# A two-block transformer kernel: the first modulation computed by column blocks, and the router's work moved into the output stage with one choice for all tokens

### What does this kernel compute?

```python
cond = jax.nn.silu(c)
mod = cond @ w_ada[l] + b_ada[l]                                  # 1024 x 6144
sh_m, sc_m, g_m, sh_f, sc_f, g_f = jnp.split(mod[:, None, :], 6, axis=-1)
h = _rms(x, norm_mix[l]) * (1.0 + sc_m) + sh_m
proj = h @ w_in[l]                                                # kv, q, ... from h
...
x = x + g_m * (mixed @ w_out[l])                                  # the output stage
h = _rms(x, norm_ffn[l]) * (1.0 + sc_f) + sh_f
x = x + g_f * _moe(h, w_router[l], b_router[l], w_gu[l], b_gu[l], w_dn[l], b_dn[l])
```

### Which lines change?

Two edits are made together.

**First modulation.** `w_ada` for shift and scale comes as eight column blocks of 256 columns by all 1024 rows: even blocks hold the shift, odd ones the scale, of two channel tiles. For each block DVE adds seven of the eight row tiles (seven operations 256 wide), and PE adds the eighth with products one column wide and the column sum (`pe_ada_columns`). So shift and scale of tiles 0 and 1 are there after blocks 0 and 1. The scaling, the modulation and the products of kv are interleaved with the later blocks; kv runs tiles 0 to 3, then PE takes blocks 6 and 7, then kv runs tiles 4 to 7. The kv chunk is asked for between blocks 5 and 6. The narrow weights and `rel_bias` are asked for by SP after the last block, no longer by ACT, and the bias rows they feed come after kv. ACT now asks for three transfers and then turns to `cond`.

**Router.** h of the second norm is written as rs * (x * gain) + shift, with rs a number per token. So `x * gain` is taken tile by tile in the output stage: ACT writes it to `hT`, PE multiplies it with `w_router` and turns it to token rows (`pe_router_tile`), while DVE adds up the squares (`dve_sum_squares`). Ahead of the eight `out` tiles stand `dve_router_rows` and `pe_router_rows`, which make the shift as a row and its product with `w_router`. After the last tile only small work is left: rs per token (4 numbers a lane), four operations 1024 wide on the token rows, four on the logits, and one choice for all 512 tokens at once (`dve_top_experts`). The token rows are stored in four transfers. The gates are made after the pick for expert 0 (`dve_gates`), and the bias sum (`pe_bias_sum`, rounded operands, one pass) is moved behind the first half of expert 0, with its eight additions on DVE.

The core of the diff:

```diff
-        for k in range(DK):
-            plan_ada(0, k)
-        plan_columns("kv", w_in, C_KV, 256, (S["dense"], DENSE["kv"] + 2))
+        for j in range(DK):
+            if j == 6:
+                plan_columns("kv", w_in, C_KV, 256, (S["dense"], DENSE["kv"] + 2))
+            plan_ada_columns(j)
...
+        def pe_ada_columns(pe, j):
+
+            w, arrived = ada_chunk(j)
+            pe.wait_ge(*arrived)
+            pe.wait_ge(S["cond"], 1)
+            if j % 2 == 0 and j >= 4:
+                pe.wait_ge(S["mod"], j - 2)
+            bank = psum[4 - j // 2 % 2]
+            for c in range(2):
+                at = DK * (j % 2) + 2 * (j // 2) + c
+                cols = slice(c * P, (c + 1) * P)
+                mm(pe, bank[:, at:at + 1], [(w[:, k, cols], cond[:, k:k + 1]) for k in range(ADA_K, DK)], stop=False)
+                if c == 0:
+                    pe.wait_ge(S["ada"], j + 1)
+                ins = pe.matmul(bank[:, at:at + 1], ada_sum[j % 2][:, cols], ones[:, 0:1], start=False, stop=True)
+            ins.then_inc(S["mod_mm"], 1)
...
         def pe_input(pe):
             pe.wait_ge(S["con_in"], 16)
+            pe_ada_columns(pe, 0)
             pe.wait_ge(S["x_in"], 16)
             for k in range(DK):
-                if k >= 5:
-                    pe.wait_ge(S["xT"], k - 4)
-                turn(pe, psum[k % 5], [x_tok[:, t, k * P:(k + 1) * P] for t in range(TT)], ident).then_inc(S["x_turn"], 1)
+                if k >= 3:
+                    pe.wait_ge(S["xT"], k - 2)
+                turn(pe, psum[k % 3], [x_tok[:, t, k * P:(k + 1) * P] for t in range(TT)], ident).then_inc(S["x_turn"], 1)
                 if k:
                     pe_square(pe, k - 1, ones, psum[5], start=k == 1, stop=False)
+                if k in (3, 5):
+                    pe_ada_columns(pe, k // 2)
             pe_square(pe, DK - 1, ones, psum[5], start=False)
-            pe_modulation(pe, 0, ada_first)
+            for j in range(3, 6):
+                pe_ada_columns(pe, j)
...
+        def dve_ada_columns(dve, j):
+            w, arrived = ada_chunk(j)
+            o = ada_sum[j % 2]
+            dve.wait_ge(*arrived)
...
+            dve.tensor_scalar(o, w[:, 0, :], cond[:, 0:1], None, ALU.mult).then_inc(*dstep.up())
+            for k in range(1, ADA_K):
+                dve.wait_ge(*dstep.now())
+                dve.scalar_tensor_tensor(out=o, in0=w[:, k, :], scalar=cond[:, k:k + 1], in1=o, op0=ALU.mult, op1=ALU.add
+                                         ).then_inc(*(dstep.up() if k < ADA_K - 1 else (S["ada"], 1)))
...
         def dve_input(dve):
-            for k in range(DK - 1):
-                dve_ada(dve, 0, k, ada_first)
+            dve.wait_ge(S["vec_in"], 16)
+            dve.tensor_copy(ada_bias[:, 0:DK], V("b_ada", 0, DK)).then_inc(*dstep.up())
+            dve.tensor_scalar(ada_bias[:, DK:2 * DK], V("b_ada", DK, DK), 1.0, None, ALU.add).then_inc(*dstep.up())
+            dve.wait_ge(S["cond"], 1)
+            for j in range(4):
+                dve_ada_columns(dve, j)
+            dve_mod_columns(dve, 0)
             y = dve_rsqrt(dve, RS["x"], SQ["x"] + DK, psum[5][:, :], D, EPS)
-            dve_ada(dve, 0, DK - 1, ada_first)
-            dve.wait_ge(S["vec_in"], 16)
-            dve_modulation(dve, 0)
-            dve.wait_ge(S["mod"], 1)
-            dve.tensor_scalar(one_plus[:, :], mod[:, 8:16], 1.0, None, ALU.add).then_inc(*dstep.up())
-            dve.wait_ge(*dstep.now())
-            dve_scale_x(dve, "norm_mix", y, S["h_raw"])
-
-        def dve_scale_x(dve, gain, y, done):
-            for k in range(DK):
+            dve_ada_columns(dve, 4)
+            dve_scale_x(dve, "norm_mix", y, S["h_raw"], 0, 4)
+            dve_mod_columns(dve, 1)
+            dve_ada_columns(dve, 5)
+            dve_scale_x(dve, "norm_mix", y, S["h_raw"], 4, DK)
+            dve_mod_columns(dve, 2)
+            for j in range(6, DK):
+                dve_ada_columns(dve, j)
+            dve_mod_columns(dve, 3)
...
             pe.wait_ge(S["mix"], 16)
+            pe_router_rows(pe)
             for tile in range(DK):
                 pe_dense(pe, "out", tile // 2, tile % 2, lambda k: mixedT[:, k, :])
                 if tile:
-                    pe_square(pe, SQ["x1"] + tile - 1, ones, psum[5], start=tile == 1, stop=False)
-            pe_square(pe, SQ["x1"] + DK - 1, ones, psum[5], start=False)
+                    pe_router_tile(pe, tile - 1)
+            pe_router_sums(pe)
+            pe_router_tile(pe, DK - 1)
...
+            act_router_load(act)
+            act.wait_ge(S["sh_dup"], 4)
+            for q in range(2):
+                act.wait_ge(S["sh_turn"], q + 1)
+                act.activation(sh_row[:, 512 * q:512 * q + 512], psum[3 + q][:, :], ACT.Copy, scale=1.0).then_inc(S["sh_row"], 1)
             for tile in range(DK):
                 act.wait_ge(S["x1"], tile + 1)
                 act_square(act, SQ["x1"] + tile, xT[:, tile, :])
-            act_rsqrt(act, RS["x1"])
+                act.activation(hT[:, tile, :], xT[:, tile, :], ACT.Copy, scale=gain_f[:, tile:tile + 1]).then_inc(S["hf"], 1)
+                if tile:
+                    act_router_tile(act, tile - 1)
...
-            dve.wait_ge(S["mod"], 3)
+            dve.wait_ge(S["mod"], DK + 2)
+            dve_router_rows(dve)
             for tile in range(DK):
+                if tile:
+                    dve_sum_squares(dve, tile - 1)
...
+        def pe_router_tile(pe, k):
+
+            pe.wait_ge(S["hf"], k + 1)
+            for t in range(TT):
+                ins = pe.matmul(psum[0][:, t * E:(t + 1) * E], hT[:, k, t * P:(t + 1) * P], w_router[:, k, :],
+                                start=k == 0 and t == 0, stop=k == DK - 1 and t == TT - 1)
+            if k == DK - 1:
+                ins.then_inc(S["log_mm"], 1)
+            if k == 1:
+                pe.wait_ge(S["c_row"], 1)
+            if k >= 2:
+                pe.wait_ge(S["hd_copy"], k - 1)
+            turn(pe, psum[2 - k % 2], [hT[:, k, t * P:(t + 1) * P] for t in range(TT)], ident).then_inc(S["hd_turn"], 1)
...
         def act_router(act):
             for i in range(2):
                 act.dma_start(b_raw[E * i:E * i + E, :], io["b_gu"][0]).then_inc(S["b_w_in"], 16)
-            act.dma_start(b_dn, io["b_dn"][0]).then_inc(S["b_w_in"], 16)
-            act_modulate(act, S["hf_raw"], S["hf"], 3)
-            for n in range(8):
-                t, i = divmod(n, 2)
-                act.wait_ge(S["hd_turn"], n + 1)
-                act.activation(h_tok[:, t, 512 * i:512 * i + 512], psum[1 + n % 4][:, :], ACT.Copy, scale=1.0
-                               ).then_inc(S["hd_copy"], 1)
-            act.wait_ge(S["hd_copy"], 8)
-            act.dma_start(h_dram.rearrange("(t p) d -> p t d", p=P), h_tok).then_inc(S["h_out"], 16)
+            for i in range(3):
+                act.dma_start(b_dn_raw[E * i:E * i + E, :], io["b_dn"][0]).then_inc(S["b_dn_in"], 16)
+            act.wait_ge(S["rs_v"], RS["x1"] + 1)
+            act.activation(rs_col[:, 1, :], var_col, ACT.Sqrt).then_inc(S["rs_y"], 1)
+            act_router_tile(act, DK - 1)
             for t in range(TT):
-                act.wait_ge(S["top_sub"], t + 1)
-                act.activation(route_b, route_b, ACT.Exp).then_inc(S["top_exp"], 1)
+                act.wait_ge(S["h_row"], t + 1)
+                act.dma_start(h_dram[t * P:(t + 1) * P, :], h_tok[:, t, :]).then_inc(S["h_out"], 16)
+            act.wait_ge(S["top_sub"], 1)
+            act.activation(gate_e, gate_e, ACT.Exp).then_inc(S["top_exp"], 1)
+            act.wait_ge(S["b_dn_in"], 48)
+            act.activation(b_dn_3, b_dn_raw, ACT.Copy).then_inc(S["b_w_hi"], 1)
             act.wait_ge(S["b_w_raw"], 1)
             act.activation(b_w, b_raw, ACT.Copy).then_inc(S["b_w_hi"], 1)
...
+            dve.wait_ge(S["hd_copy"], DK)
+            dve.wait_ge(S["sh_row"], 2)
+            for t in range(TT):
+                dve.scalar_tensor_tensor(out=h_tok[:, t, :], in0=h_tok[:, t, :], scalar=y[:, t:t + 1], in1=sh_row,
+                                         op0=ALU.mult, op1=ALU.add).then_inc(S["h_row"], 1)
             dve.wait_ge(S["log_mm"], 1)
-            dve.tensor_tensor(logits, psum[0][:, 0:TT * E].rearrange("p (a b) -> p a b", a=TT),
-                              V("b_router", 0, E).unsqueeze(1).to_broadcast([P, TT, E]), ALU.add).then_inc(*dstep.up())
+            dve.wait_ge(S["c_row"], 1)
             for t in range(TT):
...
+                dve.scalar_tensor_tensor(out=logits[:, t, :], in0=psum[0][:, t * E:(t + 1) * E], scalar=y[:, t:t + 1], in1=c_row,
+                                         op0=ALU.mult, op1=ALU.add).then_inc(*dstep.up())
+            dve.wait_ge(*dstep.now())
+            for t in range(TT):
+                dve.max(best_r[:, t, :], logits[:, t, :]).then_inc(*dstep.up())
+            dve.wait_ge(*dstep.now())
+            dve_top_experts(dve)
...
+        def dve_top_experts(dve):
+
```

(7 more changed lines are left out.)

291 lines of the change are left out of this document (194 added, 97 removed).

### Where does the old version spend its time?

How to read it: one execution, slowest core, us unless ns; L and a number is a source line. 1 busy time by engine, 2 the same in 40 slices (tenths; PEclk the granted TensorE clock), 3 DMA queues, 4 the chain that set the end, 5 groups by cost and what they waited for, 6 DMA issues and landing times. The chain is left out here.

```text
span 2879.9 us, 28198 instructions
## 1 busy us (share of the span) xinstructions
PE 2598.3 (90%) x10576; PEld 1824.9 (63%) x10576; DVE 1754.5 (61%) x2439; ACT 1326.8 (46%) x1828; POOL 90.7 (3%) x52
## 2 busy tenths in 40 slices
PE   4998869989987999999999999999967999989877
PEld 2443335434444777777777777777756988766656
DVE  3347855332115788888888888888874254436653
ACT  2442232220013666666676666666644352325652
POOL 0000000000001000000000000000120000000000
PEclk8998879999986999999999999999987999999988
DMA  7120000234413899999999999999992332332210
GB/s 261 59 73 30 29 15 22 88 109 151 139 57 113 316 366 359 355 361 361 358 358 366 356 357 365 360 358 360 379 340 74 103 117 75 87 95 73 63 48 37
DMA packets 200733, 575.62 MB, mean 200 GB/s; under 512 B 14760, under 2 KB 118312, under 8 KB 164304
## 3 DMA queue, kind: packets, MB, share of 16 engines
q1 hardware_dynamic: 176128, 515.93, 48.6%
q10 hardware_dynamic: 17552, 32.66, 3.1%
q0 software_dynamic: 6912, 25.17, 2.8%
HBM read 552.73 MB, written 20.99 MB: 199 GB/s over the span
## 5 line engine op out<-in xcount | busy, mean ns | idle before, releaser
L1576 DVE TENSOR_TENSOR rounded_ring<-ring,rounded 128x1024 fp32r<-128x1024 f32 x448 | 522.4, 1220 | 27.4 <-ACT rounded L1570 23.0
L1474 PE MATMUL bank<-rounded 128*128 128x512 f32 x1408 | 455.9, 405 | 3.6 <-DVE rounded L1612 3.6
L1570 ACT ACTIVATE rounded<-ring 128x1024 fp32r<-128x1024 f32 x448 | 438.8, 1060 | 1.9 <-DMA ring<-in_w_dn 1.5
L1476 PE MATMUL bank<-rounded 128*128 128x512 f32 x1408 | 436.1, 391 | 0.0
L1474 PEld LDWEIGHTS bank<-rounded 128*128 128x128 f32 x1408 | 260.6, 189 | 79.4 <-issue 19.1
L1476 PEld LDWEIGHTS bank<-rounded 128*128 128x128 f32 x1408 | 265.1, 188 | 57.3
L1576 DVE TENSOR_TENSOR rounded_end<-work,rounded 128x1024 fp32r<-128x1024 f32 x256 | 296.3, 1219 | 4.2 <-ACT rounded L1570 4.1
L1479 PE MATMUL bank<-rounded_ring,rounded 128*128 128x512 f32 x896 | 277.3, 391 | 0.0
L139 PE MATMUL bank<-h_hi,w_hi 128*128 128x512 f32 x576 | 238.4, 414 | 26.4 <-DVE y_lo L2622 13.7
L1570 ACT ACTIVATE rounded<-work 128x1024 fp32r<-128x1024 f32 x256 | 249.9, 1057 | 8.0 <-DMA work<-in_w_dn 8.0
L139 PE MATMUL bank<-h_hi,w_lo 128*128 128x512 f32 x576 | 226.8, 394 | 0.0
(11 more groups left out here) (308 smaller groups left out, 3541.0 us busy)
## 6 DMA issues: line engine op xcount, KB each, us to landing
ring<-in_w_gu SPq DMA_DIRECT2D x192, 1024.0 KB, 6.7
work<-in_w_gu SPq DMA_DIRECT2D x64, 1024.0 KB, 5.8
work<-in_w_dn SPq DMA_DIRECT2D x64, 1024.0 KB, 6.9
ring<-in_w_dn SPq DMA_DIRECT2D x64, 1024.0 KB, 7.0
ring<-in_a_w_in SPq DMA_DIRECT2D x24, 1024.0 KB, 5.2
ring<-in_w_ada SPq DMA_DIRECT2D x17, 1024.0 KB, 5.7
expert_rows<-work ACTq DMA_DIRECT2D x32, 512.0 KB, 6.5
ring<-in_w_in SPq DMA_DIRECT2D x15, 1024.0 KB, 5.2
```

Of the source, the lines that this page charges most:

```text
L1474: pe.matmul(bank[:, :], lo, w_hi[:, n * 512:(n + 1) * 512], start=first, stop=False)
L1476: pe.matmul(bank[:, :], hi, w_hi[:, n * 512:(n + 1) * 512], start=False, stop=False)
L1570: act.activation(e_w_hi[h % E_HALVES], w, ACT.Copy).then_inc(S["e_hi"], 1)
L1576: dve.tensor_tensor(w_lo, w, e_w_hi[h % E_HALVES].bitcast(F32), ALU.subtract).then_inc(S["e_lo"], 1)
```

### What were the times without the change?

| | us |
|---|---|
| runs before, median of 3 | 2884.69 (2883.11 to 2886.47) |
| profiled execution, its own time | 2882.11 |
| its span in the trace | 2879.9 |
| TensorE busy | 2598.3 (90%) |
| VectorE busy | 1754.5 (61%) |
| ScalarE busy | 1326.8 (46%) |
| GpSimd busy | 90.7 (3%) |

### What happened to the run time?

Faster: a run takes 1.6% less time than it did.

| us | before | after |
|---|---|---|
| median of the runs | 2884.92 (2883.11 to 2886.47) | 2838.6 (2836.33 to 2839.9) |
| profiled execution, its own time | 2882.11 | 2837.53 |
| its span in the trace | 2879.9 | 2835.7 |

The ratio is 0.9844, with a 95% interval of 0.9832 to 0.9857: 46.3 us less. The forecast was 2840, with 44.5 us less. Four executions were timed of each kernel. The sum came out nearly right, but only because misses of 2 to 5.5 us in both directions cancelled.

The account below looks back on a forecast made before the run. TensorE was taken to set the pace, so its start times count: 10.4 - 10.3 + 45.4 - 1 = 44.5 us gained, 2882.1 to 2837.6, plus 2.6 for the median gives 2840 us. Range 2824 to 2861 us.

Parts of the forecast that it names:

- first part: Input stage up to the end of kv: gain 10.4 us, between 1.4 and 15.
- second part: Output stage gets longer by shift rows ahead and small products behind each tile: loss 10.3 us, between 5 and 14.
- third part: From the last out product to expert 0's first weights: 74.4 us become 29.0, gain 45.4, between 36 and 50.
- fourth part: Expert 0, with the bias sum's eight additions moved into it: loss 1 us, up to 8.
- now waits for only some 0.8 MB of weights: Input stage: the queue of vec, con and x waits for that little, so x lands at 13 us.
- x comes no earlier: Rival, input stage: queues share by bytes or age, 9 of the first 10.4 us are gone, 2849 us; chance 14 in 100.
- rival of a held gather: Before expert 0: its gather, beside the gates, takes at worst 9.5 us more, 2849 us; chance 15 in 100.
- price of 1 to 2 us: Gather for expert 0: casts in the gates and the bias addition would briefly shut GpSimd out, costing 1 to 2 us.
- it stood idle there for 3.49 us waiting for the second gather: Expert 0: TensorE's idle wait behind the first half was to cover part of the some 6 us of additions.
- the router's gain: Rival: the weight stream sets the pace, so the router's net 34 us are lost, 2874 us; chance 4 in 100.
- The slower one: Rival, output stage: the clock falls to half among the out tiles, 54 us more, 2894 us; chance 4 in 100.
- The slow end: Both 2849 us rivals together give 2859 us, with two more terms at their slow ends 2866.

Follow-up runs that it names:

- e6: Kernel before with only the narrow loads and rel_bias moved to SP behind w_ada's eight chunks, row blocks kept: 2880.45 us, 2.8 less than before.
- e3: Kernel after with column block 4 summed ahead of the root and block 5 inside it on VectorE: 2831.03 us, 52.2 less than before.
- e5: Kernel after, unchanged, timed again beside other runs: 2840.7 us, 42.6 less than before.
- e11: Kernel after with the four small products and four turns behind each of the first seven out tiles made twice: 2849.99 us, 34.5 less than before.
- e9: Kernel after without the bias sum, neither its eight products nor its eight additions: 2834.63 us, 49.9 less than before.
- e1: Kernel before with only the first edit (modulation by column blocks, narrow loads moved), old router: 2875.72 us, 7.5 less than before.
- e4: Kernel after with VectorE's 2.28 us operation on the bias weights (L1946) moved ahead of the bias sum's eight additions: 2839.2 us, 44.1 less than before.
- e2: Kernel before with only the second edit (router in the output stage, bias sum inside expert 0): 2850.44 us, 32.8 less than before.
- e7: Kernel after with the narrow loads given back to ScalarE ahead of cond, column blocks kept: 2851.1 us, 32.2 less than before.
- e8: Kernel after with blocks 4 and 5 summed early and the bias-weight operation ahead of the bias sum: 2828.33 us, 55.0 less than before.
- e10: Kernel after with expert 1's pick and index made right behind expert 0's, ahead of the gates: 2838.59 us, 45.9 less than before.

### Why was the prediction right in sum and wrong in its parts?

| part, us gained | predicted | in the trace of after |
|---|---|---|
| first part, to the end of kv | 10.4 | 10.4 |
| on the way to the output stage | 0 | -5.5 |
| second part, output stage | -10.3 | -8.3 |
| third part, router | 45.4 | 48.0 |
| fourth part, expert 0 | -1 | -3.7 |
| behind expert 0 | 0 | +3.3 |
| sum | 44.5 | 44.2 |

**First part: right, with two misses inside that cancel.** x landed at 16.7, not 13. The rule behind the step, one packet for one packet, held: 596 and 606 packets from 6 to 15 us, as 372 and 370 before. What failed is "now waits for only some 0.8 MB of weights". In the first 6 us, when the queue of vec, con and x moved only 158 packets, the other moved 1010, and by 12 us 1.40 MB of weights had gone, before x was there. By the rival "x comes no earlier" x would have come at 26.5, and e6 shows that this is where it lands with the old lines. Block 0 on the other hand was put at 16 and landed at 8.35, so the turns waited for x alone and began at 16.73 instead of 17.6. From there every step fell within 1.1 us: squares done 33.4 (34.4), root 39.4 (40.3), kv 50.4 (50.5), second half's end 69.1 (69.1), rows 70.3 (70.5). e3 confirms that chain by shortening it.

**What the sum left out: the way to the output stage.** I read that TensorE sets the pace and concluded that time saved ahead of it reaches the end whole. It did not: of 10.4 us 4.9 were left at the modulation ahead of the output stage, and the last `out` product ended at 837.96, not near 834.5. Nor does TensorE run almost without pause there: in the kernel before it stood idle 73.7 of the 682.8 us. The rows already had both levels of TensorE's clock, 2.4 GHz at 150 us and 1.2 GHz at 178 us; what the sum did not have is that the time spent at the lower one changes from program to program. Over the traces of this study the same stretch took 681.3 to 688.7 us, a spread of 7.4 that belonged into the range as such. Behind expert 0 another 3.3 us came back. Of these 1.1 lie between the closing rows of expert 0 and the last expert (1167.9 us before, 1166.8 after), and 2.2 behind, in the rest of that expert and the second block (770.1 and 767.9). There the same work took 767.9 to 775.1 us over the traces, and 771.0 in e5, the same kernel as after; that the profiled execution had the shortest of all is luck.

**Second part: 8.3 for 10.3.** The rows and the shift ahead of the `out` tiles cost 6.3 (6.6 predicted). A tile's period grew from 7.73 to 8.15, by 0.42 (0.53); the first pair of tiles was 0.55 shorter than before, since less of it lay at the lower clock (to 776.6 from 773.56, before to 776.3 from 772.14). The price of eight small products and four turns had been taken from rows at half clock, halved; e11 puts it at 1.33 a tile, close to the 1.4.

**Third part: 26.4 us for 29.0.** Two of the chained steps were shorter. The issues of five loads were put ahead of the root's table load at 0.53 each; in the trace they were done by 841.52, when the sums were, so the root is done 5.1 us behind the last product, not 6.6. And the gathered rows were there 3.1 us after GpSimd's instruction (857.83 to 860.95), not 4. The middle of the chain held: the four operations 1024 wide took 4.87 (4.92), choice and places 3.5 (4.0). The rival of a held gather did not come true for expert 0 (1.07 us). The price of 1 to 2 us that the prediction took from the Trainium skill, SBUF — State Buffer, section "Who interferes with whom", was not put to the test: the gather ended at 857.83, ahead of the casts (857.97) and the bias addition (858.96).

**Fourth part: 3.7 for 1.** The step that failed is the cover, "it stood idle there for 3.49 us waiting for the second gather". With the sum taken out (e9) only 1.36 us of that waiting is left, so there was less to hide behind. The 3.49 was one trace's figure: with the old router the same wait is 1.88 us in e1 and 2.39 in e6. And 6 us held less 3.49 idle leave 2.5, not the 1 that the prediction put down. And an instruction was not followed: the operation L1946 on VectorE keeps its place behind the eight additions, and once they stood in expert 0 it kept the turned tokens back another 2.04 us. e4 removed that wait by moving it.

**The rivals.** None came true as a whole. x came 10 us earlier, the first gather took 1.07 us, and the router's gain arrived (e2). The slower one needed six of eight tiles at half clock; only the first 3 us of the first tile were, and none of the others, and in e11 none from the first doubled interruption on. Faster by more than 0.2%, given 94 in 100, is what happened. The slow end was added up wrongly: 14 for the output stage and 8 for expert 0 on top of 2859 make about 2869, not 2866.

### What carries over to other kernels?

Find every reason for which the first product is late before pricing any of them: here an unblocked ScalarE (e6) and narrower lines (e7) were worth 4.2 and 1.3 us alone at kv's root, and together 10.4. Follow a moved step's neighbours in the queue, not only the step; one of the two misses in expert 0 was an instruction that had not moved. And where TensorE changes its clock often, put a spread of several us on any gain that has to travel through that stretch, and do not take a time that meets the forecast for proof that the gain was kept. Place waiting work into an engine's gaps: the two moves of e8 gave another 12.4 us in the medians, of which its trace shows 8.1 at kv's root.

### What did the runs show of the hardware that was not expected?

- **How two queues share.** While both had much to move, they got the same number of packets whatever the sizes: 370 and 372 with lines of 8 KB on one and 4 KB on the other (before, 14 to 24 us), 606 and 596 with 1 KB on one and mostly 4 and 9 KB on the other (after, 6 to 15 us). So the bytes went 2.64 to 1.52 MB in the first case and 0.61 to 2.95 in the second. The Trainium skill, DMA: Bandwidth & Descriptors, section "Queues, rings and completion order", says that an engine takes turns between queues by packets that hold several descriptors; equal counts go with that if the packets of both queues hold equally many, which these rows do not show.
- **An issuing engine is held by its own small loads.** The same four narrow loads held ScalarE 25.74 us, 17.79 in e7 beside the column blocks, and SP 18.17 us in e6 and 6.59 when asked for last in the kernel after. The first four chunks of `w_ada`, 1 MB each, held SP 2.13 us with lines of 8 KB (before) and 13.23 with lines of 1 KB (after).
- **The same 1824 products took TensorE 609.1 or 615.4 us** in the kernels before and after, which up to there differ only ahead of them. The clock accounts for it: 86.3 and 98.7 us of the busy time lay at the lower level.
- **A gather of 128 rows took 0.94 to 1.08, 1.67 to 1.77, or 10.53 to 10.54 us** of GpSimd's time in the first eight gathers of each kernel, the last for the second gather in every kernel here except e10, each time beside four operations of the next pick and the first subtractions of expert 0.
